# Running the next block's RMSNorm and transposes inside the key, value and output stages of a hybrid decoder layer

## Chip, cores and metric

The kernel runs on the 8 cores of one Trainium2 chip; each core computes half of one sequence (2048 rows of a batch of 4 x 4096) and shares nothing with the others. The time is that of the slowest core, in microseconds (us).

## What is computed

One decoder layer with two mixers side by side:

```python
h = rms_norm(x, norm_g)
z = h @ w_in                       # 2048 -> 7168
a_val, a_glu, a_gate, q, k, v, b_gate = jnp.split(z, SPLIT_POINTS, axis=-1)
u = a_val * jax.nn.sigmoid(a_glu)
u = causal_depthwise_conv(u, conv_w, conv_b)          # width 31
u = jax.nn.silu(layer_norm(u, conv_norm_g, conv_norm_b))
y_a = (u @ conv_pw_w + conv_pw_b) * jax.nn.silu(a_gate)
q = rms_norm(q.reshape(bsz, s, 16, 64), q_norm_g)
k = rms_norm(k.reshape(bsz, s, 16, 64), k_norm_g)
o = dilated_attention_mixture(q, k, v)                # (128,1), (512,4), (2048,16)
y_b = o.reshape(bsz, s, 1024) * jax.nn.silu(b_gate)
return x + jnp.concatenate([y_a, y_b], axis=-1) @ w_out
```

Sums over 2048 or 1024 columns are taken in bfloat16 matmuls with float32 accumulation.

## The kernel before

A core works through four blocks of 1024 rows (`TB`). Blocks 0 and 1 are the rows ahead of its own half, from which only keys, values and the tail of the conv input are needed; blocks 2 and 3 are its own. The stages run one after the other:

- `stage_hT` (called S0 here): for each of 8 tiles of 128 rows, step A loads `xt` (1 MB) on SP's queue and computes on ACT the sum of squares (Square, line 363) and the inverse root (Ln 365, Exp 367); step B multiplies on DVE into `xn` (372) and transposes on PE, 16 matmuls against `ident` (381), into two PSUM banks; step C copies the banks to `hT`, one half on ACT (390), one on DVE (392). The steps are staggered: iteration `it` does A of tile `it`, B of `it-1`, C of `it-2`, in ten iterations. The gain vector `gbt` (1 MB) is loaded first.
- `stage_kv`: for 8 pairs of heads, `proj_fm` makes 32 matmuls into a pair of PSUM banks (406), `head_norm` squares on ACT (417), sums over heads on PE (420), takes Ln and Exp on ACT (423, 425) and scales on DVE into `kTo` (426), which SP stores to `kT_s`. Then the values: 2 x 8 tiles of 16 matmuls (453), evicted by ACT (459) or DVE (461), and one store of 2 MB to `v_s`.
- `stage_conv_halo` (block 1 only): 16 small products (485) for the conv's tail, from four weight blocks.
- `stage_conv`, `stage_attn`, `stage_out` (blocks 2 and 3). `stage_out` makes 32 groups of 16 matmuls (1003); each is added to an `xr` tile of the input on DVE (1008) and stored; `xr` has 3 buffers, `ot` 2, and SP issues load n+1 ahead of store n.

Each engine takes its instructions in the order in which the code records them, and waits by semaphores for what an instruction reads or overwrites. Weights come as blocks of 2 MB (bfloat16) into three buffers `wbuf`, all through POOL's queue, in order. The activations of a stage lie in an arena that the next stage reuses; `P.fence()` lets each engine's first instruction on arena data wait for all that used the arena before, DMAs too. PSUM has eight banks, or four pairs, taken in turn by `next_bank` and `next_pair`.

Of the kernel before, what the change touches and what calls it, by code (L numbers as in the profile page):

```python
# [13 lines left out]
D = 2048  # L14
# [242 lines left out]
def build_program():  # L257
# [28 lines left out]
    for i in range(3):  # L286
        off = A.pp
        wbuf.append(A.persist(f"wbuf{i}", [128, 16, 512], BF16))
        wbuf_pw.append(A._mk(f"wbufpw{i}", [128, 8, 1024], BF16, off))
        wreg.append(Reg(f"wbuf{i}"))  # L290
    mixT = A.persist("mixT", [128, 16, TB], BF16)
    mix_r = [Reg(f"mix{c}") for c in range(16)]
    ident = A.persist("ident", [128, 128], BF16)
# [25 lines left out]

    def next_pair():  # L320
# [25 lines left out]
    def stage_hT(blk):  # L346
        A.reset()
        xt = [A.arena(f"xt{i}", [128, D], F32) for i in range(2)]
        xn = [A.arena(f"xn{i}", [128, D], BF16) for i in range(2)]
        sq, sq_r = A.arena("sq", [128, D], BF16)  # L350
        gbt, gbt_r = A.arena("gbt", [128, D], F32)
        ss = [A.arena(f"ss{i}", [128, 1], F32) for i in range(2)]
        rs = [A.arena(f"rs{i}", [128, 1], F32) for i in range(2)]
        P.fence()
# [14 lines left out]
        def stB(tt):  # L369
# [6 lines left out]
            for half in range(2):  # L376
                b = next_bank()
# [16 lines left out]
        for it in range(8 + 2):  # L394
# [35 lines left out]
    def stage_kv(blk):  # L430
        A.reset()
        vnat, vnat_r = A.arena("vnat", [128, 8, 16, 65], BF16)
        tmps = [(A.arena(f"ksq{i}", [128, TB], BF16), A.arena(f"kln{i}", [128, TB], F32)) for i in range(2)]
        kTo = [A.arena(f"kTo{i}", [128, TB], BF16) for i in range(2)]
        P.fence()
# [36 lines left out]
    def stage_conv_halo():  # L472
        A.reset()
        th, th_r = A.arena("th", [128, 128], F32)
        hv, hv_r = A.arena("hv", [128, 128], F32)
        P.fence()
# [600 lines left out]
```

How the kernel before makes its waits and increments, by code:

```python
            def run(engname, e):  # L165
                waited = {}
                def wait(sem, val):
                    k = id(sem)
                    if waited.get(k, 0) >= val:
                        return
                    waited[k] = val
                    e.wait_ge(sem, val)
                for op in by_eng.get(engname, []):
                    for d in op.deps:
                        wait(d.sem, d.ticket)
                    if op.is_dma:
                        if dprev[op.idx] > 0:
                            wait(op.sem, dprev[op.idx])
                        op.fn(e).then_inc(op.sem, 16)
                    else:
                        ins = op.fn(e)
                        if op.signal:
                            ins.then_inc(op.sem, 1)
                if engname == "sp":
                    for op in final_wait_ops:
                        wait(op.sem, op.ticket)
```

## Time and profile before

| what | us |
| --- | --- |
| median of 2 runs | 2763.84 |
| the two runs | 2710.35, 2817.32 |
| the profiled execution | 2702.0 |
| its span on the slowest core (core 0) | 2700.5 |
| spans of the 8 cores | 2643.4 to 2700.5 |
| PE busy | 1971.1 (73%) |
| DVE busy | 1024.3 (38%) |
| ACT busy | 980.4 (36%) |

PE is TensorE, DVE is VectorE, ACT is ScalarE, SP is SyncE (which issues most loads and stores), POOL is GpSimd (which issues the weight loads). The profile times every instruction of one execution on the slowest core, counted from the first instruction. A busy share is a mean over stages with different limits, so the stages are read one by one. The granted clock is the share of 2.4 GHz at which PE ran: 1.0, or 0.5 for 1.2 GHz.

### The profile page before, as it was taken

To read this page: it belongs to the slowest core of one execution; us is meant where nothing else is said; L and a number is where in the kernel's file an instruction comes from. 1 tells how busy PE (TensorE), PEld (TensorE's weight loads), DVE (VectorE), ACT (ScalarE), POOL (GpSimd) and SP (SyncE) were. 2 spreads that over 40 slices of the span, in tenths; PEclk is the share of its full clock that TensorE was granted. 3 is DMA by queue.
4 is the path that set the end of the run, shared out by engine and by line. 5 is a ranking of instruction groups with operands and counts; after the bars stand their busy time and mean duration, and the time that the engine had idled before them with its cause. 6 is when DMAs were issued, how large, how long until landed. Compare 5 with 4: busy or idle time off the path is not lost.

```text
span 2700.5 us, 33277 instructions; the slowest of 8 cores (2643.4 to 2700.5 us)
## 1 busy us (share of the span) xinstructions
PE 1971.1 (73%) x11334; PEld 1021.1 (38%) x11520; DVE 1024.3 (38%) x1477; ACT 980.4 (36%) x1727; POOL 56.9 (2%) x54
## 2 busy tenths in 40 slices
PE   0585488258799895878867942888989678587689
PEld 0332234223344342444435421343433244354544
DVE  0310310121087561555545113115776235355422
ACT  0420430232054532566644003313445155466500
POOL 0000000000000000000000000000000000000000
PEclk9998598669899997888876975998999888788689
DMA  8256345935512426253351983242331523622545
GB/s 148 97 90 118 116 83 95 197 87 86 94 28 36 63 32 119 66 100 82 71 91 38 192 188 126 55 86 48 63 63 32 81 62 73 117 59 69 95 116 169
DMA packets 250261, 245.06 MB, mean 91 GB/s; under 512 B 116048, under 2 KB 214736, under 8 KB 245488
## 3 DMA queue, kind: packets, MB, share of 16 engines
q0 software_dynamic: 101152, 104.86, 26.5%
q1 hardware_dynamic: 148944, 138.06, 18.6%
q8 instruction: 96, 1.57, 0.2%
q14 instruction: 69, 0.57, 0.1%
HBM read 313.94 MB, written 33.82 MB: 129 GB/s over the span
## 4 chain that ended last, share of the span: by engine, by line
PE 52%; DMA 19%; ACT 12%; DVE 8%; issue 7%; SPq 0%; ACTq 0%; DVEq 0%; POOLq 0%
PE PP L406 9%; PE PP L519 8%; PE PP L453 8%; PE PP L761 8%; DMA xt<-xe 5%; PE PP L565 4%; PE PP L1003 4%; DMA xr<-xe 4%; DMA d_s<-acc 2%; DMA wbuf<-w_in 2%; PE PP L934 2%; PE PP L653 2%; PE PP L902 2%; DMA v_s<-vnat 2%; ACT pt L918 2%
## 5 line engine op out<-in xcount | busy, mean ns | idle before, releaser
L761 PE MATMUL PP<-hT,wbuf 128*128 128x512 bf16 x966 | 291.5, 438 | 122.7 <-ACT pt L918 60.9
L406 PE MATMUL PP<-hT,wbuf 128*128 128x512 bf16 x1506 | 344.3, 386 | 12.2 <-DVE vnat L436 8.2
L920 DVE TENSOR_TENSOR pt<-pt,mask 128x256 bf16<-128x256 bf16 (+1 forms) x512 | 174.3, 356 | 371.2 <-ACT pt L918 361.8
L381 PE MATMUL PP<-ident,xn 128*128 128x128 bf16 x512 | 58.5, 306 | 304.5 <-DVE xn L372 162.9
L918 ACT ACTIVATE pt<-PP 128x256 bf16<-128x256 f32 (+1 forms) x512 | 222.1, 487 | 113.0 <-PE PP L905 68.5
L519 PE MATMUL PP<-hT,wbuf 128*128 128x512 bf16 x998 | 230.6, 389 | 34.6 <-DMA v_s<-vnat 24.8
L1003 PE MATMUL PP<-wbuf,mixT 128*128 128x512 bf16 x1002 | 227.6, 388 | 17.9 <-DVE mixT L882 16.0
L453 PE MATMUL PP<-wbuf,hT 128*128 128x512 bf16 x1004 | 223.5, 382 | 5.6 <-ACT kln L423 4.0
L406 PEld LDWEIGHTS PP<-hT,wbuf 128*128 128x128 bf16 x1536 | 152.3, 99 | 198.4 <-issue 23.9
L934 PE MATMUL PP<-pt,vt 128*65 128x128 bf16 x1024 | 175.9, 251 | 29.2 <-DVE acc L844 22.4
L761 PEld LDWEIGHTS PP<-hT,wbuf 128*128 128x128 bf16 x1024 | 103.6, 110 | 235.9 <-issue 185.0
L937 PE MATMUL PP<-pt,vt 128*65 128x128 bf16 x1024 | 172.6, 247 | 0.0
L381 PEld LDWEIGHTS PP<-ident,xn 128*128 128x128 bf16 x512 | 51.5, 141 | 311.7 <-issue 311.7
L519 PEld LDWEIGHTS PP<-hT,wbuf 128*128 128x128 bf16 x1024 | 102.0, 100 | 161.7 <-issue 46.9
L363 ACT ACTIVATE sq<-xt 128x2048 bf16<-128x2048 f32 x32 | 61.1, 1909 | 280.2 <-issue 159.7
L902 PE MATMUL PP<-q16b,kTw 64*128 64x128 bf16 x512 | 96.6, 261 | 89.4 <-ACT pt L918 89.2
L1003 PEld LDWEIGHTS PP<-wbuf,mixT 128*128 128x128 bf16 x1024 | 102.0, 100 | 143.1 <-issue 27.5
L453 PEld LDWEIGHTS PP<-wbuf,hT 128*128 128x128 bf16 x1024 | 100.6, 98 | 128.3 <-issue 10.1
L934 PEld LDWEIGHTS PP<-pt,vt 128*65 128x65 bf16 x1024 | 125.0, 127 | 59.8 <-issue 47.1
L565 PE MATMUL PP<-ubf,wd 128*128 128x512 bf16 x602 | 136.6, 384 | 12.3 <-ACT wd L559 11.9
L426 DVE SCALAR_TENSOR_TENSOR kTo<-PP,qkg,kln 128x1024 bf16<-128x1024 f32 x32 | 41.1, 1284 | 266.7 <-ACT kln L425 266.7
L937 PEld LDWEIGHTS PP<-pt,vt 128*65 128x65 bf16 x1024 | 133.0, 130 | 0.0
(104 smaller groups left out, 2429.9 us busy)
## 6 DMA issues: line engine op xcount, KB each, us to landing
wbuf<-w_in POOLq DMA_DIRECT2D x40, 2048.0 KB, 19.0
xt<-xe SPq DMA_DIRECT2D x32, 1024.0 KB, 5.1
vt<-v_s SPq DMA_DIRECT2D x32, 520.0 KB, 5.0
wbuf<-w_out POOLq DMA_DIRECT2D x8, 2048.0 KB, 22.1
xr<-xe SPq DMA_DIRECT2D x64, 256.0 KB, 5.0
out<-ot SPq DMA_DIRECT2D x64, 256.0 KB, 3.2
kTw<-kT_s SPq DMA_DIRECT2D x16, 768.0 KB, 7.6
v_s<-vnat SPq DMA_DIRECT2D x4, 2080.0 KB, 12.1
```

Source lines behind the costliest of these rows:

```text
L381: P.pe(lambda e, b=b, c8=c8, c=c: e.transpose(out=bank_bf(b)[:, c8, :], in_=n_t[:, c * 128:(c + 1) * 128], identity=ident[:]), R=[n_r, con ...
L406: P.pe(lambda e, p=p, half=half, c=c: e.matmul(PP[p][:, half * 512:half * 512 + 512], lhsT=wb[:, c, j * 128:(j + 1) * 128], rhs=hT[:, c, h ...
L453: P.pe(lambda e, b=b, c=c, tt=tt, wb=wb: e.matmul(bank_ap(b), lhsT=hT[:, c, tt * 128:(tt + 1) * 128], rhs=wb[:, c, :], start=(c == 0), sto ...
L519: P.pe(lambda e, half=half, ck=ck: e.matmul(PP[p][:, half * 512:half * 512 + 512], lhsT=wb[:, ck, j * 128:(j + 1) * 128], rhs=hT[:, ck, ha ...
L565: P.pe(lambda e, half=half, n_=n_, k=k, pc=pc, wd_t=wd_t, ub_t=ub_t: e.matmul(PP[pc][:, half * 512:half * 512 + 512], lhsT=wd_t[:, n_, :], ...
L761: P.pe(lambda e, c=c: e.matmul(bank_ap(BQ), lhsT=wb[:, c, j * 128:(j + 1) * 128], rhs=hT[:, c, half * 512:half * 512 + 512], start=(c == 0 ...
L902: P.pe(lambda e, base=base, rhs=rhs, kA0=kA0, ks=ks: e.matmul(bank_ap(sb)[:, base:base + QN], lhsT=k_t[hb:hb + 64, sl(kA0, 128, ks)], rhs=rhs,
L918: P.act(lambda e: e.activation(out=v(p_t[:]), in_=v(bank_ap(sb)), func=AF.Exp, scale=0.125), R=[preg[sb]], W=[p_r])
L920: P.dve(lambda e: e.tensor_tensor(out=v(p_t[:]), in0=v(p_t[:]), in1=v(mask[:]), op=ALU.mult), R=[p_r, const_r], W=[p_r])
L934: P.pe(lambda e, oc=oc, base=base, vA=vA: e.matmul(bank_ap(ob)[0:65, oc:oc + QN], lhsT=v_t[:, vA, h, :], rhs=p_t[:, base:base + QN], start ...
L937: P.pe(lambda e, oc=oc, base=base, vB=vB: e.matmul(bank_ap(ob)[0:65, oc:oc + QN], lhsT=v_t[:, vB, h, :], rhs=p_t[:, base + QN:base + 2 * Q ...
L1003: P.pe(lambda e, b=b, c=c, tt=tt, wb=wb: e.matmul(bank_ap(b), lhsT=mixT[:, c, tt * 128:(tt + 1) * 128], rhs=wb[:, c, :], start=(c == 0), s ...
```

## The change

S0 becomes a generator, `s0_gen`, one iteration for each `next`; each iteration issues step A of one tile, step B of the one before and step C of the one before that. Block 0's S0 still runs alone. Block 1's runs inside block 0's `stage_kv`, block 2's inside block 1's `stage_kv` and `stage_conv_halo`, block 3's inside block 2's `stage_out`. A call stands behind each of the 8 key pairs, behind each fourth value tile, behind each second conv channel of the halo, and behind each third output group. Since block 1's `hT` is made while block 0's is read, there is a second buffer `hTB`, in the memory of `mixT`, which blocks 0 and 1 don't use. While a generator runs (`PS["split"]`), the stage around it takes PSUM banks 0 to 3 and S0 takes 4 to 7. Block 1's `stage_kv` and the halo now share one arena with no fence between them.

```diff
+    hTB = A._mk("hTB", [128, 16, TB], BF16, mix_off)
+    hTB_r = [Reg(f"hTB{t}", arena=True) for t in range(8)]
...
     def next_pair():
         ctr["pair"] += 1
-        return ctr["pair"] % 4
+        return ctr["pair"] % (2 if PS["split"] else 4)
...
     def next_bank():
         ctr["bank"] += 1
-        return ctr["bank"] % 8
+        return ctr["bank"] % (4 if PS["split"] else 8)
+
+    def s0_bank():
+        ctr["s0b"] = ctr.get("s0b", 0) + 1
+        return 4 + ctr["s0b"] % 4
...
-    def stage_hT(blk):
...
+    def s0_gen(blk, hT, hT_r, bufs):
...
             if 0 <= it - 2 < 8:
                 stC(it - 2)
+            yield
...
                 P.dma("sp", kT_s[hp, :, blk * TB:(blk + 1) * TB], ko[:], R=[ko_r], W=[kTs_r[hp][blk]])
+                if bg is not None:
+                    next(bg, None)
...
+                if bg is not None and tt % 4 == 3:
+                    next(bg, None)
...
+                if bgen is not None and c % 2 == 1:
+                    next(bgen, None)
...
                 out_ops.append(P.dma("sp", out_d[row0:row0 + 128, cb * 512:cb * 512 + 512], o_t[:], R=[o_r]))
                 n += 1
-
-    for blk in range(NB):
-        stage_hT(blk)
-        stage_kv(blk)
-        if blk == 1:
-            stage_conv_halo()
-        if blk >= 2:
-            stage_conv(blk)
-            stage_attn(blk)
-            stage_out(blk)
+                if bg is not None and n % 3 == 0:
+                    next(bg, None)
+        if bg is not None:
+            run_all(bg)
+        PS["split"] = False
...
+    PS["split"] = True
+    g = s0_gen(1, *HB, b0)
+    stage_kv(0, kvb, bg=g)
+    run_all(g)
+    A.reset()
+    kvb, chb, b0 = kv_alloc(), ch_alloc(), s0_alloc()
+    P.fence()
+    H.update(t=HB[0], r=HB[1])
+    g = s0_gen(2, *HA, b0)
+    stage_kv(1, kvb, bg=g)
+    stage_conv_halo(chb, bgen=g)
+    run_all(g)
+    PS["split"] = False
```

Three places show how instructions move. The line numbers differ between the two programs: 381 becomes 395 (transposes), 406 becomes 426 (projection), 420 becomes 440 (sum over heads), 372 becomes 386 (`xn`), 426 becomes 446 (`kTo`), 392 becomes 406 (copy to `hT`), 1008 becomes 1042 (output addition). The first place is PE in the key stage of block 0, before:

```order
L406 MATMUL PP<-hT_43,wbuf_2_44 128x512 x32
L420 MATMUL PP<-ksq_31_73,onesbd_52 128x512 x2
L406 MATMUL PP<-hT_43,wbuf_2_44 128x512 x32
L420 MATMUL PP<-ksq_33_75,onesbd_52 128x512 x2
L406 MATMUL PP<-hT_43,wbuf_2_44 128x512 x32
L420 MATMUL PP<-ksq_31_73,onesbd_52 128x512 x2
```

The same place on PE in the changed program, from block 0's first projection:

```order
L426 MATMUL PP<-hT_43,wbuf_2_44 128x512 x32
L440 MATMUL PP<-ksq_32_74,onesbd_53 128x512 x2
L426 MATMUL PP<-hT_43,wbuf_2_44 128x512 x32
L440 MATMUL PP<-ksq_34_76,onesbd_53 128x512 x2
L395 MATMUL PP<-ident_52,xn_40_82 128x128 x16
L426 MATMUL PP<-hT_43,wbuf_2_44 128x512 x32
L440 MATMUL PP<-ksq_32_74,onesbd_53 128x512 x2
L395 MATMUL PP<-ident_52,xn_41_83 128x128 x16
```

From the second period on, the 16 transposes of one tile stand between the sum over heads and the next projection. The second place is DVE in the same stage of the changed program (before, the `kTo` rows stand there alone):

```order
L446 SCALAR_TENSOR_TENSOR kTo_36_78<-PP,qkg_60,kln_33_75 128x1024
L446 SCALAR_TENSOR_TENSOR kTo_37_79<-PP,qkg_60,kln_35_77 128x1024
L386 SCALAR_TENSOR_TENSOR xn_40_82<-xt_38_80,rs_46_88,gbt_85 128x2048
L446 SCALAR_TENSOR_TENSOR kTo_36_78<-PP,qkg_60,kln_33_75 128x1024
L386 SCALAR_TENSOR_TENSOR xn_41_83<-xt_39_81,rs_47_89,gbt_85 128x2048
L406 COPY hTB_51<-PP 128x8x128
L446 SCALAR_TENSOR_TENSOR kTo_37_79<-PP,qkg_60,kln_35_77 128x1024
```

The `xn` of a tile stands behind the `kTo` of the period in which it is called. The third place is DVE in the output stage of block 2 of the changed program (before, the additions stand there alone):

```order
L1042 TENSOR_TENSOR ot_127_169<-PP,xr_131_173 128x512
L386 SCALAR_TENSOR_TENSOR xn_135_177<-xt_133_175,rs_141_183,gbt_179 128x2048
L406 COPY hT_43<-PP 128x8x128
L1042 TENSOR_TENSOR ot_128_170<-PP,xr_129_171 128x512
L1042 TENSOR_TENSOR ot_127_169<-PP,xr_130_172 128x512
L1042 TENSOR_TENSOR ot_128_170<-PP,xr_131_173 128x512
```

Between every third addition and the next stand `xn` of one tile and the copy of the tile before it.

## Rows read from the trace of the kernel before

**Rows 1.** Busy time by stretch (us from the span's start): block 1's S0.
```profile
core 0: us, PE busy (x) PEld busy (x) DVE busy (x) ACT busy (x) POOL busy (x), PEclk, DMA share, GB/s
243.00:323.00 80.00, 14.76 (x128) 13.23 (x130) 24.50 (x19) 26.59 (x40) 0.93 (x1) 0.52 0.65 171
```

**Rows 2.** Chain that ended last, in order of time: start us, us, what.
```profile
131.50 6.92 PE PP L406 x32
...
243.21 12.10 DMA v_s<-vnat
...
323.19 9.38 PE PP L406 x31
...
476.40 17.93 DMA wbuf<-w_in
...
579.52 9.22 PE PP L406 x31
...
1616.63 7.00 DMA xt<-xe
...
1689.75 8.78 PE PP L406 x31
```

**Rows 3.** Timeline, S0 of block 1: start, us, engine, line, operation, [idle before].
```profile
287.46 1.91 ACT L363 ACTIVATE sq<-xt 128x2048 bf16<-128x2048 f32 x1 [1.24 <-DMA xt<-xe]
...
290.01 0.99 ACT L390 COPY hT<-PP 128x1024 bf16<-128x1024 bf16 x1
291.11 0.69 DVE L392 COPY hT<-PP 128x1024 bf16<-128x1024 bf16 x1 [1.84 <-ACT hT L390]
291.72 2.34 DVE L372 SCALAR_TENSOR_TENSOR xn<-xt,rs,gbt 128x2048 bf16<-128x2048 f32 x1
...
294.21 1.86 PE L381 MATMUL PP<-ident,xn 128*128 128x128 bf16 x16 [2.92 <-DVE xn L372]
```

**Rows 4.** Timeline, key stage of block 0.
```profile
122.58 7.07 PE L406 MATMUL PP<-hT,wbuf 128*128 128x512 bf16 x31
...
126.73 52.83 SPq L135 DMA_DIRECT2D kT_s<-kTo  x7
129.74 1.02 ACT L417 ACTIVATE ksq<-PP 128x1024 bf16<-128x1024 f32 x1 [4.73 <-PE PP L406]
...
156.04 1.02 ACT L417 ACTIVATE ksq<-PP 128x1024 bf16<-128x1024 f32 x1 [4.68 <-PE PP L406]
...
157.95 1.02 ACT L423 ACTIVATE kln<-PP 128x1024 f32<-128x1024 f32 x1 [0.89 <-PE PP L420]
159.07 1.06 ACT L425 ACTIVATE kln<-kln 128x1024 f32<-128x1024 f32 x1
160.36 1.28 DVE L426 SCALAR_TENSOR_TENSOR kTo<-PP,qkg,kln 128x1024 bf16<-128x1024 f32 x1 [7.48 <-ACT kln L425]
164.80 1.02 ACT L417 ACTIVATE ksq<-PP 128x1024 bf16<-128x1024 f32 x1 [4.68 <-PE PP L406]
```

**Rows 5.** Timeline, output stage of block 2.
```profile
1474.30 86.00 PE L1003 MATMUL PP<-wbuf,mixT 128*128 128x512 bf16 x380 [7.60 <-DVE mixT L882]
...
1491.46 0.69 DVE L1008 TENSOR_TENSOR ot<-PP,xr 128x512 f32<-128x512 f32 x1 [5.28 <-DMA xr<-xe]
...
1492.66 0.39 SPq L135 DMA_DIRECT2D xr<-xe  x1
...
1500.51 0.69 DVE L1008 TENSOR_TENSOR ot<-PP,xr 128x512 f32<-128x512 f32 x1 [1.92 <-DMA xr<-xe]
```

**Rows 6.** Landing times: `xr` in 1470:1615; `xt` in 503:580; `out` over the span.
```profile
DMA to landing us min/median/max: 3.4/6.6/10.6
...
xt<-xe SPq DMA_DIRECT2D x8, 1024.0 KB, 10.2
...
out<-ot SPq DMA_DIRECT2D x64, 256.0 KB, 3.2
```

**Rows 7.** Costliest groups of the page: the transposes.
```profile
L381 PE MATMUL PP<-ident,xn 128*128 128x128 bf16 x512 | 58.5, 306 | 304.5 <-DVE xn L372 162.9
```

More of the change, by code:

```diff
@@ L344, in build_program, with s0_alloc @@
     out_ops = []
-    def stage_hT(blk):
[L347 to L354, printed above, removed]
+    def s0_alloc():
+        return dict(
+            xt=[A.arena(f"xt{i}", [128, D], F32) for i in range(2)],
+            xn=[A.arena(f"xn{i}", [128, D], BF16) for i in range(2)],
+            sq=A.arena("sq", [128, D], BF16),
+            gbt=A.arena("gbt", [128, D], F32),
+            ss=[A.arena(f"ss{i}", [128, 1], F32) for i in range(2)],
+            rs=[A.arena(f"rs{i}", [128, 1], F32) for i in range(2)])
+    def s0_gen(blk, hT, hT_r, bufs):
+        xt, xn, ss, rs = bufs["xt"], bufs["xn"], bufs["ss"], bufs["rs"]
+        sq, sq_r = bufs["sq"]
+        gbt, gbt_r = bufs["gbt"]
         P.dma("sp", gbt[:], gb, W=[gbt_r])
@@ L376, in stB @@
             for half in range(2):
[L377 removed]
+                b = s0_bank()
                 banks[tt].append(b)
@@ L400, in stage_hT, with run_all @@
                 stC(it - 2)
+            yield
+    def run_all(gen):
+        for _ in gen:
+            pass
     def proj_fm(wb, w_r, j):
         p = next_pair()
+        hT, hT_r = H["t"], H["r"]
         for half in range(2):
@@ L428, in head_norm, with kv_alloc, stage_kv @@
               R=pr(p) + [ln_r, const_r], W=dst_regs)
[L430 to L435, printed above, removed]
+    def kv_alloc():
+        return dict(vnat=A.arena("vnat", [128, 8, 16, 65], BF16),
+                    tmps=[(A.arena(f"ksq{i}", [128, TB], BF16), A.arena(f"kln{i}", [128, TB], F32)) for i in range(2)],
+                    kTo=[A.arena(f"kTo{i}", [128, TB], BF16) for i in range(2)])
+    def stage_kv(blk, bufs, bg=None):
+        vnat, vnat_r = bufs["vnat"]
+        tmps, kTo = bufs["tmps"], bufs["kTo"]
+        hT, hT_r = H["t"], H["r"]
         P.dve(lambda e: e.memset(vnat[:, :, :, 64:65], 1.0), W=[vnat_r])
@@ L470, in act_gate, with ch_alloc, stage_conv_halo @@
             P.act(lambda e: e.activation(out=hg_t[:], in_=PP[pg][:], func=AF.Copy, scale=0.5), R=pr(pg), W=[hg_r])
[L472 to L476, printed above, removed]
+    def ch_alloc():
+        return dict(th=A.arena("th", [128, 128], F32), hv=A.arena("hv", [128, 128], F32))
+    def stage_conv_halo(bufs, bgen=None):
+        th, th_r = bufs["th"]
+        hv, hv_r = bufs["hv"]
+        hT, hT_r = H["t"], H["r"]
         for wi in range(2):
@@ L981, in stage_attn, with stage_out @@
             fn()
-    def stage_out(blk):
+    def stage_out(blk, nxt=None):
         A.reset()
@@ L986, in stage_out @@
         xr = [A.arena(f"xr{i}", [128, 512], F32) for i in range(3)]
+        b0 = s0_alloc() if nxt is not None else None
         P.fence()
+        bg = s0_gen(nxt, hT, hT_r, b0) if nxt is not None else None
+        PS["split"] = bg is not None
         n = 0
@@ L1012, in stage_out @@
                 n += 1
-    for blk in range(NB):
-        stage_hT(blk)
-        stage_kv(blk)
-        if blk == 1:
-            stage_conv_halo()
-        if blk >= 2:
-            stage_conv(blk)
-            stage_attn(blk)
-            stage_out(blk)
+                if bg is not None and n % 3 == 0:
[3 more added lines that the diff above has]
+        PS["split"] = False
+    HA, HB = (hT, hT_r), (hTB, hTB_r)
+    A.reset()
+    b0 = s0_alloc()
+    P.fence()
+    run_all(s0_gen(0, *HA, b0))
+    A.reset()
+    kvb, b0 = kv_alloc(), s0_alloc()
+    P.fence()
+    H.update(t=HA[0], r=HA[1])
+    PS["split"] = True
+    g = s0_gen(1, *HB, b0)
+    stage_kv(0, kvb, bg=g)
+    run_all(g)
+    A.reset()
+    kvb, chb, b0 = kv_alloc(), ch_alloc(), s0_alloc()
+    P.fence()
+    H.update(t=HB[0], r=HB[1])
[4 more added lines that the diff above has]
+    PS["split"] = False
+    H.update(t=HA[0], r=HA[1])
+    for blk in (2, 3):
+        A.reset()
+        kvb = kv_alloc()
+        P.fence()
+        stage_kv(blk, kvb)
+        stage_conv(blk)
+        stage_attn(blk)
+        stage_out(blk, nxt=3 if blk == 2 else None)
     P.emit(final_wait_ops=out_ops)
```

3 lines of the change are left out of this document (added).

## Prediction

> **What bounds the kernel now.** I read the profile from the outside in. TensorE (PE) is busy 73% of the span of 2700.5 us, so the first question is where it stands still. The table of stretches shows one such place well: between the end of block 0's values and the start of block 1's keys, 80 us pass in which PE is busy 14.8 us, at a granted clock of 0.52 [rows 1]. This is the RMSNorm and transpose stage (S0 below). It stands three times between blocks; the first, before block 0, has nothing to hide behind and stays.
>
> The chain of work that ended last then gives the bounds of these gaps [rows 2]. After block 0 the `v_s` store starts at 243.21 and takes 12.10 us; only then do the loads of S0 begin, and block 1's first key matmul comes at 323.19. After block 1 the conv halo stands in between: its second half waits 17.93 us, from 476.40, for a weight load, and block 2's first key matmul is at 579.52. Block 3's is at 1689.75. A key projection of 32 matmuls takes 6.92 us at the full 2.4 GHz; the first one after an S0 takes 8.78 to 9.38 us, because it begins at 1.2 GHz. So a break that lets the clock fall costs 1.86 to 2.46 us.
>
> The timelines give the price of each instruction: of S0 [rows 3], of a key period in block 0 [rows 4], and of the output stage of block 2 [rows 5]. In the key stage one period of 8.76 us (156.04 to 164.80) is: Square on ACT, the sum over heads on PE, Ln, Exp, then the scaling on DVE. PE doesn't wait for the last three; it is already in the next projection. That is the cover that matters.
>
> **What the change removes.** PE no longer stands still for S0 between the blocks, but what stands before and beside S0 remains.
> - Block 0 to 1: the fence still waits for the `v_s` store, so block 1 starts at 243.21 + 12.10 = 255.3 instead of 323.19: 67.9 us less [rows 2].
> - Block 1 to 2: there is no fence ahead of the halo any more, which would save the second store's 12 us; but the halo's last weight load ends at 476.40 + 17.93 = 494.3 whoever waits, since all weights go through one POOL queue, and block 2's first key weights come behind it, another 17.9 us that S0 used to cover. Block 2 starts at about 512.3 instead of 579.52: 67.2 us less. The halo itself gets no overlap: S0 needs ten calls, and the key and value loops of block 1 make twelve.
> - Block 2 to 3: S0's time and the output stage become one; it is worked out below.
>
> **What it adds in the key loop.** The order of the changed program shows 16 transposes on PE right behind the sum over heads and ahead of the next projection, and on DVE their input (`xn`, 2048 wide) behind the scaling of `kTo`. Engines work in order, so PE now waits for a chain that it used to run past. One period becomes, from rows 3 and 4: Square to Ln 1.91, Ln to Exp 1.12, Exp to scaling 1.29, scaling 1.28, `xn` to its transposes 2.49 (291.72 to 294.21), 16 transposes 1.86, projection to the next Square 7.16 (122.58 to 129.74), and 1.86 for the clock, since PE stands still for over 6 us in it [rows 2]. The sum is 18.97 us against 8.76: 10.2 us more, seven times in each block (the first call has nothing to transpose): 71.5 us. Without the clock's part it would be 8.35 us; with 2.46 for it, 10.8.
>
> The first call has its own price. SP holds `gbt` and `xt` behind the first `kT_s` store, issued at 126.73 [rows 4], so `xt` is issued at about 127.5. ACT's Square over `xt` stands ahead of the next key Square, which was due at 129.74. With both 1 MB loads in flight `xt` took 7.00 us [rows 2]: landed 134.5, plus 2.55 from ACT's Square to its next work (287.46 to 290.01) gives 137.1, 7.3 us late. From below: with two PSUM pairs instead of four the second projection waits for the scaling (126.5 instead of 122.58, and the clock): 5.8, or 3.9 with no loss of clock. From above: a landing of 10.2 us, the median of `xt` with weight loads in flight [rows 6]: 10.5. I take 7.3.
>
> One more stall lies in the value loop, at its fourth tile: an eviction of about the 0.69 us of a 128x512 DVE instruction [rows 5], then 2.49 and 1.86: 5.0, to 7.5 with the clock's fall; I take 6.0, because PE's pause is only half as long there. The halved PSUM costs nothing more there: an eviction is over long before the fourth bank.
>
> Together 7.3 + 71.5 + 6.0 = 84.8 us for each of blocks 0 and 1. Against the 67.9 and 67.2 saved, that is **+16.9 and +17.6 us**: the stall moves from one long gap to eight short ones, and these are dearer.
>
> **The output stage of block 2.** Before, PE runs through its 32 groups without waiting (380 matmuls in 86.00 us from 1474.30), while DVE lags behind because of the `xr` loads [rows 5]; their median to landing in this stage is 6.6 us, from 3.4 to 10.6 [rows 6]. In the change S0 is called after every third group. Two loops then compete; t = 0 is the end of the addition after which the call comes.
> - PE: `xn` and transposes 2.49 + 1.86, three groups of 3.46, the clock 1.86, the addition 0.69: 17.3 us.
> - DVE and SP: `xt` is issued at 0.5 and lands 7.0 later; ACT's Square 2.55, its copy to `hT` 1.10 (290.01 to 291.11), DVE's half of the copy 0.61, which must wait for ACT's; only behind it comes the addition of the next group, 0.69. Only when this is done does SP issue that store, and then the `xr` load of two groups later (0.5 between, as 1491.46 + 0.69 to 1492.66), 6.6 to land, 0.69 to add: 20.2 us. With the shortest `xr` landing (3.4) 17.0; with `xt` at 10.2, 23.4.
>
> I take 20.2, the middle row. Eight such periods lie between the sixth and the thirtieth group. The sixth addition ended at 1500.51 + 0.69 [rows 5]; 2 MB of `gbt` and `xt` ahead of an `xr` put it at about 1505 (an estimate from the 7.00 us above). 1505 + 8 x 20.2 = 1666.6; two more groups, an addition and a store (3.2 us, [rows 6]) add about 10.5: block 3 starts at 1677 instead of 1689.75, **12.6 us less**. The bounds: 8 x 17.3 without the 4 us gives 1650, 40 less; 8 x 23.4 gives 1703, 13 more.
>
> **The sum.** The profiled execution took 2702.0 us, 1.5 outside its span. 2702.0 + 16.9 + 17.6 - 12.6 = 2723.9, so 2724 us. The median shown for before, 2763.84, is the middle between 2710.35 and 2817.32; the profiled one lies 62 us under it, and the comparison is with executions like the profiled one.
>
> **A rule of the skill against the change.** The rows price a transpose by its pitch: 16 in 1.86 us. The Trainium skill ("TensorE: Matmul & The Clock Gate", Part 4: PE-mode transpose) gives about 275 ns for one in a kernel's context. By it, 16 would be 4.4 us, an estimate from that page: 24 blocks of 16 would make the time some 61 us longer. The trace doesn't bear this out: one instruction lasts about as long, but sixteen overlap.
>
> **The rivals.**
> - *The wait is hidden after all* (faster): DVE makes `xn` while PE is still in the projection. Then each of blocks 0 and 1 would pay only the transposes, 8 x 1.86 = 15 us against 67 saved, and the output stage its low bound: 2702 - 53 - 52 - 40 = about 2557 us. It decides on whether `xn` stands before or behind `kTo` on DVE; the order has it behind. 4 in 100, and 3 in 100 that most of it comes another way.
> - *The clock doesn't come back inside a period* (slower): PE is busy some 9 us between waits of over 6. If a whole projection ran at 1.2 GHz it would take 13.8 us instead of 6.92 + 1.86: 5.1 more, 14 times, 71 us; with three groups each in the output stage (10.4 to 20.8, so a loop of 25.8) 45 more: about 2840 us. Against it: after S0 the clock is back within a projection that takes 8.78 to 9.38. 8 in 100.
> - *`xt` lands late in the key loop* (slower): issued 0.8 us behind the scaling, it has until the next Square, 2.49 + 1.86 + 7.16 + 1.86 = 13.4 us later, for landing, 2.55 and 1.10, so it is late from about 9 us on. At 10.2 each period loses 1.2 us, 17 us in all: 2741 us; it takes a landing of 14 us in every period to reach 2% of the time. 15 in 100, nearly all inside the range.
> - *The transposes don't overlap* where they stand between other matmuls (slower): their mean duration is 306 ns [rows 7], so sixteen one after the other take 4.9 us instead of 1.86. 24 times 3.0 is 73 us: 2797 us. Against it: sixteen in 1.86 us [rows 3]. This is the case of the skill's page with a longer duration. 5 in 100.
>
> **How the numbers follow.** The likeliest is the sum with its own bounds, some 65 in 100: all low 2702 - 0.6 - 40 = 2661 (no clock loss, 67.4 for a block), all high 2702 + 68 + 13 = 2783 (93.7 for a block and 8 for late `xt`). All ends at once are unlikely; the range is 2670 to 2785. A measurement of this kernel tells about 2%, 54 us, from no change. Faster by that (under 2648) is nearly the first rival alone: 0.07. Slower (over 2756) is the clock's rival, the long transposes and the upper tail of the sum: 0.21. Within 2%: 0.72.
>
> **What would show it.** Right: seven waits per block on `xn` ahead of transposes in blocks 0 and 1, about 6 us each, a granted clock below 0.9 in these key stages, a key period near 19 us; block 1 starting at about 255.3 + 84.8 = 340 us, later than the 323 of before; block 2 starting behind a weight load; output groups in threes, 17 to 23 us. Wrong: a key period under 17 us, transposes that wait for nothing, or an output stage that ends before 1650 on the clock of before.

## The result, and the profile after

The overlapped kernel is slower by a little: its time is 1.0139 times that of before, with a 95% interval of 1.0108 to 1.0170, some 38 us of 2702. That is inside the 2% that counts as no change here, in the class that the prediction thought likeliest, but on the side of the loss. Its profiled execution took 2752.5 us, with a span of 2750.9 us on core 5; the five timed ones that the ratio rests on took 2730.3 to 2751.3 us, the middle one 2739.1. The plain median over all timed executions is 2855.72 us for the change and 2704.39 for before, because it also holds those in which one die or both ran at a lower clock, six of eleven of the change and two of ten of before, which the ratio leaves out and no run here explains.

The chain of work that ended last, for core 5 up to block 2's keys (start us, us, what), answers to [rows 2]:

```profile
112.16 9.25 PE PP L426 x32
128.25 10.78 DMA xt<-xe
...
183.69 13.09 DMA xt<-xe
...
228.23 7.47 PE PP L426 x32
241.26 2.35 DVE xn L386
...
328.01 11.83 DMA v_s<-vnat
339.98 9.68 PE PP L426 x32
...
560.76 42.30 DMA wbuf<-w_in
...
605.41 8.39 PE PP L426 x32
616.59 6.92 PE PP L426 x32
625.35 6.92 PE PP L426 x32
```

Block 1's keys start at 339.98 right behind the `v_s` store, where before needed a whole S0 more and still had them at 323.19. Block 2's start behind weight loads, at 605.41 against 579.52. From there, where no S0 runs beside it, one projection follows the other every 8.76 us, as before; in the overlapped blocks the chain goes instead through `xn` on DVE and, four times, through an `xt`: once in the first call of each block (10.78 us in block 0) and once in the middle of each (13.09 us in block 0).

The stretches (busy us and instructions by engine, granted clock, DMA share, GB/s; core 5) show what became of the clock of block 0, of block 1, and of block 3's key and value stage, which has no S0 beside it:

```profile
112.00:340.00 228.00, 143.01 (x657) 66.25 (x658) 39.81 (x34) 55.72 (x72) 4.57 (x4) 0.82 0.41 91
340.00:552.00 212.00, 143.70 (x656) 66.33 (x657) 39.14 (x33) 55.70 (x72) 3.43 (x3) 0.82 0.41 91
1732.00:1896.00 164.00, 139.45 (x528) 56.35 (x526) 15.83 (x16) 29.53 (x32) 4.56 (x4) 0.80 0.39 75
```

The 0.52 of the gap [rows 1] is gone, and 0.82 over two whole blocks stands in its place. One key period of block 0, to be held against [rows 4]:

```profile
128.25 0.45 SPq L135 DMA_DIRECT2D xt<-xe  x1
...
139.12 1.91 ACT L377 ACTIVATE sq<-xt 128x2048 bf16<-128x2048 f32 x1 [13.43 <-DMA xt<-xe]
...
141.62 1.01 ACT L437 ACTIVATE ksq<-PP 128x1024 bf16<-128x1024 f32 x1
...
146.15 1.28 DVE L446 SCALAR_TENSOR_TENSOR kTo<-PP,qkg,kln 128x1024 bf16<-128x1024 f32 x1 [19.08 <-ACT kln L445]
147.35 2.34 DVE L386 SCALAR_TENSOR_TENSOR xn<-xt,rs,gbt 128x2048 bf16<-128x2048 f32 x1
149.84 1.86 PE L395 MATMUL PP<-ident,xn 128*128 128x128 bf16 x16 [6.06 <-DVE xn L386]
151.50 8.38 PE L426 MATMUL PP<-hT,wbuf 128*128 128x512 bf16 x32
159.97 1.02 ACT L437 ACTIVATE ksq<-PP 128x1024 bf16<-128x1024 f32 x1 [3.44 <-PE PP L426]
```

It is 18.35 us from one Square (141.62) to the next (159.97), where before had 8.76. PE stands still for 6.06 us until `xn` is there, then makes 16 transposes in 1.86 us, and its projection takes 8.38 us. The table of PE's waits from 110 to 610 us says the same for both blocks (us in total, times, longest):

```profile
PE PP L395 <- DVE xn L386: 93.4, 16, 6.3
PE PP L440 <- ACT ksq L437: 39.3, 16, 7.0
PE PP L514 <- DMA wbuf<-w_in: 28.5, 2, 16.8
```

In the sums below a stage is the mean over the eight cores, between the first matmul of it and of the next, worked out from the profiled execution's trace; this levels differences between the cores. In us:

| stage | before | after | change | predicted |
|---|---|---|---|---|
| block 0: keys, values, to block 1's keys | 209.4 | 224.8 | +15.4 | +16.9 |
| block 1: keys, values, halo, to block 2's keys | 253.8 | 265.5 | +11.7 | +17.6 |
| block 2: output, to block 3's keys | 228.1 | 234.4 | +6.4 | -12.6 |
| block 3: keys and values | 140.3 | 150.9 | +10.7 | 0 |

The other stages differ by 0.6 to 5.5 us each, about 5 us less in all. The end of the last output matmul, also as a mean, went from 2668 to 2707 us.

### The profile page after: what moved, and what is told of

Its sections match the earlier page's. It is cut to its first block, busy times and chain, and to the rows that moved or that the text cites. A ratio compares the mean times of both kernels' runs of the same rounds, so it can differ in the third digit from the quotient of the medians.

```text
span 2750.9 us, 33329 instructions; the slowest of 8 cores (2673.7 to 2750.9 us)
## 1 busy us (share of the span) xinstructions
PE 2044.1 (74%) x11520; PEld 1031.0 (37%) x11520; DVE 1022.7 (37%) x1477; ACT 979.2 (36%) x1727; POOL 56.9 (2%) x54
## 4 chain that ended last, share of the span: by engine, by line
PE 55%; DMA 17%; ACT 13%; DVE 7%; issue 7%; SPq 0%; ACTq 0%; DVEq 0%; POOL 0%; POOLq 0%
PE PP L478 9%; PE PP L550 8%; PE PP L426 8%; PE PP L792 8%; PE PP L1037 5%; DMA xt<-xe 5%; PE PP L596 4%; DMA wbuf<-w_in 3%; PE PP L965 2%; DMA d_s<-acc 2%; PE PP L933 2%; DMA xr<-xe 2%; PE PP L684 2%; PE PP L968 2%; DVE xn L386 2%
## 5 line engine op out<-in xcount | busy, mean ns | idle before, releaser
L792 PE MATMUL PP<-hT,wbuf 128*128 128x512 bf16 x1024 | 308.4, 440 | 116.5 <-ACT pt L949 57.0
L426 PE MATMUL PP<-hT,wbuf 128*128 128x512 bf16 x1280 | 306.6, 404 | 22.0 <-issue 15.9
L1037 PE MATMUL PP<-wbuf,mixT 128*128 128x512 bf16 x1024 | 244.4, 404 | 15.6 <-DVE mixT L913 15.6
L550 PE MATMUL PP<-hT,wbuf 128*128 128x512 bf16 x1024 | 232.0, 389 | 31.7 <-DMA v_s<-vnat 23.5
L426 PEld LDWEIGHTS PP<-hT,wbuf 128*128 128x128 bf16 x1280 | 131.3, 103 | 192.0 <-issue 79.8
L792 PEld LDWEIGHTS PP<-hT,wbuf 128*128 128x128 bf16 x1024 | 104.0, 111 | 236.9 <-issue 187.1
L478 PE MATMUL PP<-wbuf,hT 128*128 128x512 bf16 x768 | 179.4, 400 | 1.3 <-ACT kln L443 1.3
L550 PEld LDWEIGHTS PP<-hT,wbuf 128*128 128x128 bf16 x1024 | 101.8, 100 | 159.9 <-issue 44.7
L596 PE MATMUL PP<-ubf,wd 128*128 128x512 bf16 x608 | 138.4, 387 | 11.7 <-ACT wd L590 11.7
L590 ACT ACTIVATE wd<-ident,convw 128x128 bf16<-128x128 bf16 x304 | 122.0, 401 | 26.6
## 6 DMA issues: line engine op xcount, KB each, us to landing
v_s<-vnat SPq DMA_DIRECT2D x4, 2080.0 KB, 10.7
```

The source lines that it names most:

```text
L426: P.pe(lambda e, p=p, half=half, c=c: e.matmul(PP[p][:, half * 512:half * 512 + 512], lhsT=wb[:, c, j * 128:(j + 1) * 128], rhs=hT[:, c, h ...
L478: P.pe(lambda e, b=b, c=c, tt=tt, wb=wb: e.matmul(bank_ap(b), lhsT=hT[:, c, tt * 128:(tt + 1) * 128], rhs=wb[:, c, :], start=(c == 0), sto ...
L550: P.pe(lambda e, half=half, ck=ck: e.matmul(PP[p][:, half * 512:half * 512 + 512], lhsT=wb[:, ck, j * 128:(j + 1) * 128], rhs=hT[:, ck, ha ...
L590: P.act(lambda e, n_=n_, k=k, c=c, wd_t=wd_t: e.activation(out=wd_t[:, n_, :], in_=ident[:], func=AF.Copy, scale=convw[:, c, k:k + 1]), R= ...
L596: P.pe(lambda e, half=half, n_=n_, k=k, pc=pc, wd_t=wd_t, ub_t=ub_t: e.matmul(PP[pc][:, half * 512:half * 512 + 512], lhsT=wd_t[:, n_, :], ...
L792: P.pe(lambda e, c=c: e.matmul(bank_ap(BQ), lhsT=wb[:, c, j * 128:(j + 1) * 128], rhs=hT[:, c, half * 512:half * 512 + 512], start=(c == 0 ...
```

## The experiments

Theory A, from the prediction: in blocks 0 and 1 the loss is a handover between engines that work in order. PE waits for `xn`, `xn` stands behind `kTo` on DVE, and seven or eight such waits a block cost more than the gap they replace. Rival B: the clock, which falls in each wait, is what costs. Rival C: the loads of S0 and the halved PSUM bind as soon as `xn` doesn't. For the output stage, which had come out 19 us worse than the sum, the theory became that the lists of waits behind the fences cost it. Twelve kernels tell these apart. Each ratio below is to the kernel before on the same chip, with its 95% interval.

**One half at a time.** `e1_keys_only` keeps the overlap with the key and value stages and gives block 3's S0 back its own place; `e2_output_only` does the reverse.

```
# e1
-        stage_out(blk, nxt=3 if blk == 2 else None)
+        stage_out(blk)
+        if blk == 2:
+            A.reset()
+            b0 = s0_alloc()
+            P.fence()
+            run_all(s0_gen(3, *HA, b0))
# e2
+    for blk in (0, 1, 2):
+        A.reset()
+        b0 = s0_alloc()
+        P.fence()
+        run_all(s0_gen(blk, *HA, b0))
...
+        stage_kv(blk, kvb)
```

> The change in blocks 0 and 1 alone; block 3's S0 runs by itself behind block 2's output stage, as before. Theory (the key stages lose because PE waits for xn in its order): on the trace of the change blocks 0 and 1 with the halo took some 27 us more than before on the mean over cores, so about 2731 us, 1.010 of before. Rival (the key stages break even, and all that was lost comes from the output stage): within 0.3% of before.

> The change in block 2's output stage alone; the S0 of blocks 1 and 2 run by themselves, as before. The prediction's sum had 12.6 us less here: about 2691, 0.995 of before. The trace of the change has 6 us more from the first output group to block 3's first key matmul, so about 2710, 1.002. Rival (all of the loss is here): 1.010 or more.

Measured: `e1_keys_only` 1.0110 (1.0069 to 1.0151), `e2_output_only` 1.0049 (1.0021 to 1.0076). The first is as expected. The second is on the wrong side of the prediction's own term: the overlap with the output stage loses about 13 us (0.0049 of 2702) where 12.6 were to be gained. In the means over the cores the stage itself is 2.9 us longer than before (231.0) and block 3's keys behind it 5.8 us (146.0). The two together make 1.016, near the 1.0139 of the whole change, so the losses are those of the parts and not of their coming together.

**The handover taken away.** `e3_late_transposes` issues the transposes one call after their `xn`, so that PE finds it done.

```
+        def stT(tt):            # the 16 transposes, out of stB
...
-        for it in range(8 + 2):
+        for it in range(8 + 3):
             if it < 8:
                 stA(it)
+            if 0 <= it - 2 < 8:
+                stT(it - 2)
             if 0 <= it - 1 < 8:
                 stB(it - 1)
-            if 0 <= it - 2 < 8:
-                stC(it - 2)
+            if 0 <= it - 3 < 8:
+                stC(it - 3)
```

> The change with one edit: the 16 transposes of a tile are issued one call later than its xn, so that xn is there when PE comes to them; eleven iterations instead of ten. Theory (in-order wait for xn): a key period falls from about 18.5 us to the 8.76 of before plus 1 to 1.9 us of transposes, some 8 us less, 14 times, and the output loop by up to 3 us, 8 times: about 2610 us, 0.965 of before. Rival (halved PSUM, two PSUM pairs, or the S0 loads hold the key stage): 2720 us or more, and the transposes still wait, then for something else.

Measured: 0.9912 (0.9882 to 0.9941), 61 us better than the change, and only half of what A had expected. PE's waits in blocks 0 and 1 (core 7):

```profile
PE PP L445 <- ACT ksq L442: 61.5, 18, 10.7
PE PP L431 <- DVE kTo L451: 42.9, 14, 3.8
PE PP L398 <- DVE xn L386: 1.3, 1, 1.3
```

and the longest entry of ACT's waits there:

```profile
ACT sq L377 <- DMA xt<-xe: 167.0, 16, 15.1
```

The wait on `xn` is gone as A said, and two others took its place. PE waits 14 times for `kTo` before it may write the pair again, because only two PSUM pairs are left. And it waits for the Square of the keys, because ACT, which works in order too, stands in S0's Square until `xt` lands. The mean key period only fell from 18.6 to 16.5 us.

**The lists of waits.** `e4_merged_waits` (on the change) and `e5_before_merged` (on before) keep one wait for each semaphore, the highest, where the fence had put one for each open DMA.

```
+                    last = {}
                     for d in op.deps:
+                        if id(d.sem) not in last or last[id(d.sem)].ticket < d.ticket:
+                            last[id(d.sem)] = d
+                    for d in last.values():
                         wait(d.sem, d.ticket)
```

> The change with one edit: an instruction that waits for several DMAs on one semaphore waits only for the last of them (a later value implies the earlier ones). Theory (the 8.9 us that PE stands still between the first xn of block 3 and its transposes, and the 9.1 us ahead of block 3's first key matmul, on all eight cores alike, are the fence's list of some 70 to 100 waits, about 0.09 us each): both fall to 2 to 3 us, and ACT's and DVE's like them: 12 to 20 us less than the change, about 2722. Rival (code that isn't loaded yet): no difference from the change.

> The kernel before with merged waits. In its trace PE starts block 3's first two tiles of transposes some 15 us after their xn; if that is the fence's list, which this edit shortens, block 3 starts 12 us earlier, and the other stages by 1 to 3 each: 2675 to 2690. Rival (code loading): no difference.

Measured: 1.0086 (1.0048 to 1.0124) and 0.9963 (0.9944 to 0.9982), so 14 us less than the change, as expected, and 10 us less than before, less than expected (2690 to 2705 us, where 2675 to 2690 had been put). The intervals of the change and of `e4_merged_waits` overlap; the stages below tell more than the ratio. The price of a list is read at one place, block 3's first transposes, in four kernels (core 5; first the `xn` that they need, then the transposes; `x2` stands for two tiles of 2.34 us). Before:

```profile
1640.26 4.61 DVE L372 SCALAR_TENSOR_TENSOR xn<-xt,rs,gbt 128x2048 bf16<-128x2048 f32 x2 [21.92 <-ACT rs L367]
...
1658.42 0.80 PE L381 MATMUL PP<-ident,xn 128*128 128x128 bf16 x6 [63.88 <-issue]
```

`e5_before_merged`:

```profile
1633.40 4.62 DVE L376 SCALAR_TENSOR_TENSOR xn<-xt,rs,gbt 128x2048 bf16<-128x2048 f32 x2 [15.83 <-ACT rs L371]
...
1638.60 1.65 PE L385 MATMUL PP<-ident,xn 128*128 128x128 bf16 x14 [48.23 <-issue]
```

The change:

```profile
1544.74 2.35 DVE L386 SCALAR_TENSOR_TENSOR xn<-xt,rs,gbt 128x2048 bf16<-128x2048 f32 x1 [3.00 <-ACT rs L381]
...
1555.95 1.33 PE L395 MATMUL PP<-ident,xn 128*128 128x128 bf16 x11 [27.30 <-issue]
```

`e4_merged_waits`:

```profile
1544.54 2.35 DVE L390 SCALAR_TENSOR_TENSOR xn<-xt,rs,gbt 128x2048 bf16<-128x2048 f32 x1 [0.79 <-ACT rs L385]
...
1549.46 1.76 PE L399 MATMUL PP<-ident,xn 128*128 128x128 bf16 x15 [15.19 <-DMA out<-ot]
```

From the end of the first `xn` to the first transpose it is 15.8, 2.9, 8.9 and 2.6 us. The program puts 145, 26, 81 and 23 waits on PE there (counted in its order of instructions): 0.11 us for a wait in each of the four. The profile calls this time "issue" and never names it as a wait. The 95 waits that stand ahead of DVE's first addition of the output stage are another such list, which before has too, and take 10.40 us (the change, core 5):

```profile
1519.71 1.29 DVE L1042 TENSOR_TENSOR ot<-PP,xr 128x512 f32<-128x512 f32 x2 [10.40 <-issue]
```

With the lists short, the output stage up to block 3's keys takes 218.4 us in `e4_merged_waits`. That is 16.0 less than in the change and 9.7 less than the 228.1 of before, near the 12.6 that the prediction had. But `e5_before_merged` has 215.6: with short lists on both sides the overlap with the output stage still gains nothing. In `e5_before_merged` only block 3's S0 became shorter (104.4 to 92.3 us); elsewhere other work covers the lists.

**The order of the copies.** `e6_copies_first` puts the copies to `hT` ahead of S0's Square within a call, against the chain that the prediction took as the binding one in the output stage (a late `xt`, then the copy, then the addition).

```
         for it in range(8 + 2):
+            if 0 <= it - 2 < 8:
+                stC(it - 2)
             if it < 8:
                 stA(it)
             if 0 <= it - 1 < 8:
                 stB(it - 1)
-            if 0 <= it - 2 < 8:
-                stC(it - 2)
```

> The change with one edit: in each call the copies to hT (step C) are issued ahead of the Square of step A. In the trace of the change DVE stands 66.4 us in block 2's output stage before its copies, because ACT's half of them stands behind a Square that waits for xt, and the next addition stands behind DVE's copy. Theory (this chain sets the output loop, 20.2 us against 17.3 for PE's): the loop falls to 17 to 18 us, 16 to 24 us less than the change; blocks 0 and 1 alike. Rival (PE's chain sets it): within 0.3% of the change, 1.014 of before.

Measured: 1.0123 (1.0094 to 1.0152), no different from the change, where 16 to 24 us less had been expected. The stages did move: output and S0 to block 3 from 234.4 to 219.4 us, and blocks 0 and 1 by 5 us more each. DVE's waits in the output stage of the change (core 5, 1496 to 1735 us) had named that chain first, its half of the copy behind ACT's:

```profile
DVE hT L406 <- ACT hT L404: 66.4, 6, 13.7
DVE ot L1042 <- DMA xr<-xe: 46.5, 10, 9.3
DVE ot L1042 <- PE PP L1037: 43.3, 10, 15.8
```

In `e6_copies_first` (core 1, 1480 to 1720 us) it is gone, and DVE waits for PE's groups instead, and still for `xr`:

```profile
DVE ot L1042 <- PE PP L1037: 93.6, 19, 15.7
DVE ot L1042 <- DMA xr<-xe: 48.2, 11, 11.1
```

**The clock.** `e7_filler` leaves the wait for `xn` where it is, but lets PE multiply into the empty bank while it waits for `xn`. This adds work that the result doesn't need.

```
+            if blk in (1, 2):
+                for k in range(24):
+                    b = banks[tt][0]
+                    P.pe(lambda e, b=b: e.matmul(bank_ap(b), lhsT=ident[:], rhs=mask128[:], start=True, stop=True),
+                         R=[const_r], W=[preg[b]])
```

> The change with 24 matmuls of 128x512 into S0's next bank ahead of each tile's transposes in blocks 1 and 2's S0 (their result is overwritten by the transposes): PE is busy some 5.2 of the 6.2 us in which it waited. Theory (a term of the sum of 1.86 us a period is the clock that falls in this wait): the projections behind them take 7.1 us again instead of 7.6 to 9.2, 14 times 1.0 to 1.9, so 14 to 26 us less than the change, though the wait for xn is as long. Rival (the clock isn't kept by these matmuls, or the fillers delay the transposes): as slow as the change or slower.

Measured: 1.0024 (1.0000 to 1.0048), 31 us less than the change by the ratio. One of the waits (core 1), with the filler, the transposes and the projection:

```profile
168.66 5.34 PE L393 MATMUL PP<-mask,ident 128*128 128x512 bf16 x24
...
175.02 1.05 PE L399 MATMUL PP<-ident,xn 128*128 128x128 bf16 x16 [1.02 <-DVE xn L386]
175.91 7.07 PE L430 MATMUL PP<-hT,wbuf 128*128 128x512 bf16 x32
```

Sixteen transposes take 1.05 us here instead of 1.86, and the projection 7.07 instead of 8.15 as a mean; the granted clock from 112 to 250 us is 0.94, where the change has 0.78. Blocks 0 and 1 took 9.3 and 8.3 us less, over eight waits each: 1.0 to 1.2 us for a wait. That is less than the 1.9 us of the rows, partly because the one period in each block that a late `xt` holds doesn't get shorter (21 to 22 us as a mean in both kernels), and because the stall in the value loop has nothing to gain: its transposes take 1.05 us in the change too. So 17.5 of the 31 us lie where the fillers stand. Some 10 more lie in the output stage (5.5 less than in the change) and in block 3's keys (4.7 less), which have no fillers; no run shows that they come of them. B is thus true and the smaller part. The key period only fell to 17.4 us, because the wait for `xn` itself stands.

**What binds behind it.** `e11_loads_alone` leaves the handover as it is and issues each `xt` one call earlier (and the first two before the stage begins). `e9_three_pairs` takes the late transposes and gives the projections three PSUM pairs and S0 two banks; with so few, transposes and copies have to come first in a call, as the copies do in `e6_copies_first`. `e12_two_pairs` has late transposes and early loads on two pairs, and its copies, too, come first in a call; `e10_early_loads` has all three, and `e8_all_together` the merged waits besides.

```
# e9, on e3
-        return ctr["pair"] % (2 if PS["split"] else 4)
+        return ctr["pair"] % (3 if PS["split"] else 4)
...
-        return 4 + ctr["s0b"] % 4
+        return 6 + ctr["s0b"] % 2
...
+                stT(it - 2)
+                stC(it - 2)
             if it < 8:
                 stA(it)
             if 0 <= it - 1 < 8:
                 stB(it - 1)
# e10 on e9, e12 on e3, e11 on the change
+            if it == 0:
+                ldx(0)
+                ldx(1)
...
                 stB(it - 1)
+                if it + 1 < 8:
+                    ldx(it + 1)
...
+        if bg is not None:
+            next(bg, None)      # at the start of stage_kv and of stage_out
```

> The late transposes with PSUM shared out otherwise: three pairs for the stage around, one for S0, whose copies to hT follow its transposes in the same call and stand ahead of the next Square on ACT. Theory (with two pairs, projection j+1 writes the pair that kTo of j still reads: 3.1 to 3.8 us of waiting in each of 14 key periods in the run of the late transposes, 43 us, and most of the clock's loss with it): 45 to 70 us less than that run, 2610 to 2635 us. Rival (only the xt loads hold the key stage, PE then waits for ksq instead): 2665 us or more.

> The three pairs, and each xt load issued one call ahead of its Square, the first two ahead of the stage. Theory (in the run of the late transposes PE waited 61.5 us for ksq, of which some 20 are there before; the rest is ACT standing in Square's wait for xt, and the first call alone is 10 us in each block): 30 to 60 us less than the three pairs, about 2575. Rival (the loads were late for want of DMA bandwidth, not of time): less than 15 us.

> The early loads and the merged waits together. If the two don't share time, 10 to 20 us less than the early loads: about 2560 us, faster than before by some 5%.

> The change with the early xt loads alone; the transposes still stand in the call of their xn, and PSUM is halved. Theory (PE's wait for xn sets the key period of the change, and the xt loads have slack in it): only the first call of each block gains, 10 us, and the output loop 2 to 3 us each: 25 to 45 us less than the change, 0.998 to 1.005 of before. Rival (the loads alone were the cause, since they brought 90 us on top of the late transposes): 80 us less or more, 0.985.

> Late transposes and early loads with PSUM halved, as in the change (copies one call behind the transposes). Theory (the pair that kTo still reads costs 3.1 to 3.8 us in each of 16 periods once nothing else holds PE): blocks 0 and 1 together 45 to 75 us more than with three pairs, about 2630 us, 0.969. Rival (the third pair did little also here, as the 25 us between the late transposes with two and three pairs lay mostly in the output stage): within 15 us of the early loads with three pairs.

Measured:

| kernel | late transposes | early loads | pairs | ratio (95%) | key period (first left out), us |
|---|---|---|---|---|---|
| the change | no | no | 2 | 1.0139 (1.0108 to 1.0170) | 18.6 |
| `e11_loads_alone` | no | yes | 2 | 0.9983 (0.9959 to 1.0007) | 17.9 |
| `e3_late_transposes` | yes | no | 2 | 0.9912 (0.9882 to 0.9941) | 16.5 |
| `e9_three_pairs` | yes | no | 3 | 0.9784 (0.9753 to 0.9814) | 16.1 |
| `e12_two_pairs` | yes | yes | 2 | 0.9648 (0.9619 to 0.9678) | 14.3 |
| `e10_early_loads` | yes | yes | 3 | 0.9488 (0.9462 to 0.9514) | 10.4 |
| `e8_all_together` | yes, merged waits | yes | 3 | 0.9498 (0.9463 to 0.9532) | 10.4 |

Late transposes alone are worth 61 us and early loads alone 42; together, on two pairs, 133, some 30 more than their sum (with the copies first besides, which alone had changed nothing in all). A third pair is worth 43 us once the loads are early; in the stages the gain lies in blocks 0 and 1 alone (24.6 and 26.0 us), where PE had waited for the shared pair, and the output stage keeps its 185 us. `e11_loads_alone` came out as its theory had it; so did blocks 0 and 1 of `e12_two_pairs`, though its time was 17 us under the expected 2630. Without early loads `e9_three_pairs` is 35 us better than `e3_late_transposes`, but only about 4 us of it lie in each of the key and value stages of blocks 0 and 1; 28 lie in the output stage, where the order of the copies alone had been worth 15. The runs behind its ratio took 2643 to 2660 us, more than the expected 2610 to 2635. What PE waits for in the key and value stages shows why. In `e9_three_pairs` (core 2):

```profile
PE PP L444 <- ACT ksq L441: 101.4, 16, 13.4
```

In `e11_loads_alone` (core 7):

```profile
PE PP L397 <- DVE xn L388: 98.6, 16, 6.2
```

And in `e12_two_pairs` (core 6):

```profile
PE PP L438 <- DVE kTo L458: 44.1, 14, 3.8
```

One chain stands out in each, and each time another one: the late load ahead of the keys' Square on ACT, the handover, the shared pair. In `e10_early_loads` (core 7) little is left of the last two, and of the first 38.0 us, where before has 23 to 25 (cores 0, 5 and 7):

```profile
PE PP L451 <- ACT ksq L448: 38.0, 16, 9.9
...
PE PP L400 <- DVE xn L388: 7.9, 2, 4.1
```

The timeline of one of its key periods:

```profile
149.06 0.59 PE L451 MATMUL PP<-ksq,onesbd 128*128 128x512 bf16 x2 [1.38 <-ACT ksq L448]
149.49 1.06 PE L400 MATMUL PP<-ident,xn 128*128 128x128 bf16 x16
150.38 7.07 PE L437 MATMUL PP<-hT,wbuf 128*128 128x512 bf16 x32
157.54 1.02 ACT L448 ACTIVATE ksq<-PP 128x1024 bf16<-128x1024 f32 x1 [2.18 <-PE PP L437]
```

Sum over heads, transposes, projection follow each other at full speed, and PE waits only for the keys' Square, 1.38 us here and some 1.3 before: this is the overlap that the change was to bring. Blocks 0 and 1 take 157.6 and 203.2 us instead of 209.4 and 253.8, the output stage to block 3's keys 185.1 instead of 228.1. `e10_early_loads` is the best kernel here, 5% faster than before: those that its ratio rests on took 2562 to 2575 us, and 2575 had been expected. The merged waits added nothing to it, against an expectation of 10 to 20 us less: the list ahead of block 3's first transposes is short there too (23 waits for 81), but the output stage only fell from 185.1 to 182.0 us and block 1 rose from 203.2 to 206.5. What covers the rest isn't shown.

## Why the prediction was right or wrong

**The size.** The sum said +22 us against the profiled execution of before; the ratio gives +38, the means over the cores +39. Term by term, blocks 0 and 1 came out 7.4 us better than forecast and the stages that the sum left alone 5 us better, the output stage 19 us worse, and block 3's keys, which the sum put at nothing, 10.7 us worse. That the sum still lies within 17 us is luck: its errors go to both sides.

**The handover in the key loop was right.** `xn` behind `kTo`, PE held for 6 us, sixteen transposes, then the projection: all of it stands in the timeline, and the sum of 18.97 us for a period compares with a mean of 18.7 and 18.5 in blocks 0 and 1. `e3_late_transposes` shows it by taking the wait away (93.4 us of waiting become 1.3). Block 1 was forecast for 340 us and begins at 339.98 on core 5; block 2 does begin behind a weight load. What was saved was right too: 66.5 us as a mean between the blocks 0 and 1 (67.9 forecast), and 70.2 around the halo (67.2 forecast), of which 14.3 stand ahead of it and 66.7 behind it, while the halo itself took 10.8 more. The price of the key and value loops was 81.9 us in block 0 and 82.0 in block 1, where 84.8 was forecast.

**Inside these loops the terms were off and nearly cancelled.** The clock was put at 1.86 us on the projection and cost 1.1: a projection behind a wait takes 8.15 us as a mean over the cores, and 7.07 at full clock. (The transposes stood in the sum at the 1.86 us that they took.) On the other side, the rival of the late `xt`, put at 15 in 100, came true in one period of each block: there the Square of the keys begins 4.5 us late as a mean in block 0 and 3.0 in block 1, on core 5 behind the landing of 13.09 us, beyond the 9 us from which the prediction said that it binds. In all other periods behind the first it isn't late, so the rival costs some 7 us in all where the prediction put 17. Without that one period the mean is 18.0 us and not 18.6; that it compares so well with 18.97 is partly luck. The first call cost 9.9 and 10.4 us more than a period of before (first intervals of 18.61 and 19.17 us), near the upper bound of 10.5 and not the 7.3 that was taken. The stall at the value loop's fourth tile cost 4.3 us and not 6.0.

**The rival that the clock doesn't come back** was rightly held small. A projection takes 7.5 to 9.2 us behind a wait, and not the 13.8 that the lower level would give it.

**The rule on the transposes** did not come true. The Trainium skill ("TensorE: Matmul & The Clock Gate", Part 4: PE-mode transpose) has about 275 ns for one, which for sixteen one after the other would be 4.4 us, an estimate from that page. The length of one is near that here, 306 ns [rows 7], but sixteen overlap: the rows have 1.86 us for them behind a wait and 1.05 to 1.06 us at full clock, so as a price for sixteen the trace does not agree.

**The output term failed: -12.6 forecast, +6.4 measured.** Its period was nearly right (21.0 us between transposes as a mean over the cores, 20.2 forecast). What failed was the step that set its beginning. The sum let the first transposes follow the sixth addition by 2.5 us, some 44 us after the stage's first output matmul (the sixth addition begins 37.2 us after it in before, plus 0.7, plus the 4 us for the loads, plus 2.5). In the trace of the change they come after 57.8. The sixth addition is at 43.4 instead of 41; `xn` is ready at 49.0, because `xt` had landed later than the addition; and then PE works through 81 waits, 8.8 us, behind a fence that the prediction had not priced. Those are 13 us of the 19; the slower period adds 5 over its seven repetitions, and the last stretch 2 (the shares come from means over the cores, the forecast from core 0, hence the one us too many). That the lists are a real cost and not only a place where time shows up is what `e4_merged_waits` says: 16 us less in just this stage, the lists on DVE and ACT included. Its first transposes come after 44.8 us, where the prediction had them. The old fence had 145 waits, and they stood in the time of before as 15.8 us of "issue" ahead of S0: the prediction counted S0's time as gone with them, and did not ask where the new fence's list would stand.

**Block 3's key stage was put at nothing, and cost 10.7 us.** About 5.7 of it is a fence's list again, which now stands at the start of this stage: the 61 waits ahead of ACT's first Square of the keys (4 in before) take 3.4 us, PE stands 4.57 us behind them where before had 1.43, and the next projection is slow (the change, core 1):

```profile
1746.88 1.03 ACT L437 ACTIVATE ksq<-PP 128x1024 bf16<-128x1024 f32 x1 [40.27 <-issue]
...
1748.05 1.01 PE L440 MATMUL PP<-ksq,onesbd 128*128 128x512 bf16 x2 [4.57 <-ACT ksq L437]
1748.86 9.01 PE L426 MATMUL PP<-hT,wbuf 128*128 128x512 bf16 x32
```

On six cores of the change the stage takes 144 to 147 us, and its mean over the cores is 145 to 149 us in every experiment with an overlapped output stage and the full lists. Without the overlap there the mean is 140.3 to 140.5 (`e1_keys_only`, `e5_before_merged`), and with the overlap and merged waits 141.1 (`e4_merged_waits`) and 143.1 (`e8_all_together`).

The other 5 us of the mean come from cores 4 and 5, which took 167 and 165 us. Their granted clock over the 164 us from 1732 is 0.81 and 0.80, against 0.93 to 0.96 on the others in the same stretch of their own spans, and a projection of core 5 takes 8.58 us in the middle of it, where one at full clock has 6.92 to 7.07:

```profile
1758.94 8.58 PE L426 MATMUL PP<-hT,wbuf 128*128 128x512 bf16 x32
```

Core 5 is the slowest, so this is probably a part of why the profiled execution lies 13 us above the middle of the five. What lowers the clock there, no run settles; it stays open.

**The range and the chances.** 2670 to 2785 holds all times behind the ratio, and the class with the largest chance, within 2%, came true. It does not hold the plain median of 2855.72: the two times shown of before lay 107 us apart, and a range made of the terms of the sum alone had nothing in it for such a spread.

## What to carry to other kernels

Work that was woven into another loop paid here only once it no longer made an in-order engine wait: issue the consumer one call later than its producer, the load one call earlier than its user, and leave the host loop enough PSUM that it doesn't wait for its own eviction. Here one chain stood close behind the other, so that mending one gave half of what it promised and mending all gave more than the sum of the parts (61, 42 and together 133 us, and 43 more for the third pair). And count the waits that a fence puts ahead of the first instruction on each engine: they cost time where no other work covers them, also at the start of a stage that the change doesn't touch, and the profile shows them only as "issue".

## What the runs showed of the hardware that was not expected

- A wait whose event is long past still takes its time: 0.11 us each, the same for lists of 23, 26, 81 and 145 waits on PE, and for 95 on DVE. On ACT 61 of them took 3.4 us, 0.055 each.
- A wait of some 6 us in a dense stream of matmuls costs more than itself: sixteen transposes behind it take 1.86 us instead of 1.05, and the projection 7.5 to 9.2 (8.15 as a mean) instead of 7.07. Filler matmuls in the wait bring both back to full speed without making the wait itself shorter; the two blocks with fillers became 17.5 us shorter over sixteen waits.
- The load of one 1 MB `xt` landed after 6.1 us at the median in this kernel, but after 9.3 to 13.1 where the chain of core 5 went through it: for work that runs in order, the late ones count.
- Two cores of one die had a granted clock of 0.81 and 0.80 in block 3's key stage, while the other two of that die had 0.94 and 0.96 in the same stretch of their spans. In `e3_late_transposes` it was cores 6 and 7 (0.83 and 0.84 from 1655 to 1815 us, the others 0.91 to 0.94).
